# Attention operands kept by grid columns, and a third buffer for modulation weights

## The diff under test

Queries, keys and values are stored for each chunk of four grid rows by columns (column first, then row). A band of 32 columns is then one run of 128 elements inside the chunk, so bands overlap in place, keys need 512 elements for 512 tokens instead of 1024, and each block is copied by one instruction instead of four. TensorE reads queries and writes results as runs of 64. Where the denominators (ScalarE's logarithm) and the numerators (VectorE's product) are read from PSUM, latent blocks are read back in token order. The bias table is transposed on its way in. The room set free holds a third buffer for modulation chunks, and the order of loads on GpSimd's queue shifts by one chunk. Output weight 5 moves to the early loads.

```diff
-                L.QT[n], L.gs[n], L.KT[n] = LA.bf16(2560), LA.bf16(2560), LA.bf16(4608)
+                L.QT[n], L.gs[n], L.KT[n] = LA.bf16(2560), LA.bf16(2560), LA.bf16(2560)
...
+                if n == 0:
+                    spare = LA.f32(8192 - LA.off)
-            L.VT = [LA.bf16(1024) for _ in range(2)]
+            L.VT = [LA.bf16(512) for _ in range(2)]
...
-            L.wm = [yT_all[:, 6 + n, 0:2048].rearrange("p (k n) -> p k n", k=8) for n in range(2)]
+            L.wm = [v.rearrange("p (k n) -> p k n", k=8) for v in (yT_all[:, 6, 0:2048], yT_all[:, 7, 0:2048], spare[:, 0:1024].bitcast(BF16))]
...
+    def by_columns(v):
+        return v.rearrange("p (a r c) -> p a c r", r=4, c=64)
+    def from_columns(v):
+        return v.rearrange("p (a c r) -> p a r c", r=4, c=64)
+    def in_rows(v):
+        return v.rearrange("p (a r c) -> p a r c", r=4, c=64)
     def band(a, j):
-        return slice(512 * a + 128 * j, 512 * a + 128 * (j + 1))
+        return slice(256 * a + 4 * BANDS[j], 256 * a + 4 * BANDS[j] + 128)
...
     def at_o(hh, a, j):
-        return grid(banks[4 + hh])[:, 4 * (a % 2):4 * (a % 2) + 4, 16 * j:16 * j + 16]
+        c0 = 256 * (a % 2) + 64 * j
+        return banks[4 + hh][:, c0:c0 + 64]
...
-        return sg[f"wout{k}" if l == 1 or k >= 5 else f"wout_early{k}"]
+        return sg[f"wout{k}" if l == 1 or k >= 6 else f"wout_early{k}"]
...   TensorE: transposed values, scores
-                        ins = pe.transpose(out=..., in_=at_vtbuf(L, hp, b)[:, t * 128:(t + 1) * 128], identity=ident_b)
+                        cols = slice(128 * t, 128 * (t + 1)) if b == 4 else band(t // 4, t % 4)
+                        ins = pe.transpose(out=..., in_=at_vtbuf(L, hp, b)[:, cols], identity=ident_b)
...
-                                qs = grid(QT[hs, 256 * i:256 * (i + 1)])[:, :, 16 * j:16 * j + 16]
+                                qs = QT[hs, 256 * i + 64 * j:256 * i + 64 * (j + 1)]
...   ScalarE: value projections out of PSUM
-                        for j in range(4):
-                            ins = act.activation(out=banded(VT, j), in_=banded(bk, j), func=AF.Copy)
+                    if b < 4:
+                        VT, bk = VT.rearrange("p (a c r) -> p a c r", a=2, r=4), by_columns(bk)
+                    act.activation(out=VT, in_=bk, func=AF.Copy).then_inc(*sg["at_taken_act"].up(x))
...   ScalarE: denominators
-                    act.activation(out=rd[64 * hh:64 * hh + 64, :], in_=banks[4 + hh][64 - 64 * hh:128 - 64 * hh, :], func=AF.Ln)...
+                    out, den = rd[64 * hh:64 * hh + 64, :], banks[4 + hh][64 - 64 * hh:128 - 64 * hh, :]
+                    if m % 5:
+                        out, den = in_rows(out), from_columns(den)
+                    act.activation(out=out, in_=den, func=AF.Ln)...
...   VectorE: queries and keys out of PSUM, numerators
-                        ins = ts(L.QT[hp % 2][:, 512 * b:512 * (b + 1)], bk, 0.125, ALU.mult)
...
-                            for j in range(4):
-                                ins = dve.tensor_copy(out=banded(KT[:, 0:1024], j), in_=banded(bk, j))
+                    dst = (L.QT if w == "Q" else L.KT)[hp % 2][:, 512 * b:512 * (b + 1)]
+                    if b < 4:
+                        dst, bk = dst.rearrange("p (a c r) -> p a c r", a=2, r=4), by_columns(bk)
+                    ins = ts(dst, bk, 0.125, ALU.mult) if w == "Q" else dve.tensor_copy(out=dst, in_=bk)
...
-                    tt(num[hs, :], banks[4 + hh][hs, :], L.rd[hs, :], ALU.mult)...
+                    out, top, rd = num[hs, :], banks[4 + hh][hs, :], L.rd[hs, :]
+                    if m % 5:
+                        out, top, rd = in_rows(out), from_columns(top), in_rows(rd)
+                    tt(out, top, rd, ALU.mult)...
...   GpSimd's queue
-                    if i >= 2:
-                        q.wait_ge(*sg["at_x"].at(("M", i - 2)))
+                    if i >= 3:
+                        q.wait_ge(*sg["at_x"].at(("M", i - 3)))
...
-            modulation(0, 1, 2)
+            modulation(0, 1, 2, 3)
             weights(0)
-            modulation(3, 4, 5, 6, 7, 8)
+            modulation(4, 5, 6, 7, 8, 9)
             cached(2)
-            modulation(9, 10)
+            modulation(10, 11)
             weights(1)
-            modulation(11, 12, 13, 14, 15)
+            modulation(12, 13, 14, 15)
...
-            for k in range(5):
+            for k in range(6):
                 load_wout(pool, 0, k)
...   SyncE, after the stage
-                for k in range(5, 8):
+                for k in range(6, 8):
                     load_wout(sp, l, k)
```

More of the change, by code:

```diff
@@ L497, in at_taken @@
         return sg["at_taken_act" if x[0] in ("G", "N", "T") else "at_taken_dve"].at(x)
-    def grid(v):
-        return v.rearrange("p (r c) -> p r c", c=64)
-    def band(a, j):
-        return slice(512 * a + 128 * j, 512 * a + 128 * (j + 1))
[L507 to L512, removed]
+    def by_columns(v):
[4 more added lines that the diff above has]
+        return v.rearrange("p (a r c) -> p a r c", r=4, c=64)
+    def band(a, j):
+        return slice(256 * a + 4 * BANDS[j], 256 * a + 4 * BANDS[j] + 128)
     def at_o(hh, a, j):
-        return grid(banks[4 + hh])[:, 4 * (a % 2):4 * (a % 2) + 4, 16 * j:16 * j + 16]
+        c0 = 256 * (a % 2) + 64 * j
+        return banks[4 + hh][:, c0:c0 + 64]
     def stage_ends(p):
@@ L742, in X @@
                     for t in range(8 if b < 4 else 4):
-                        ins = pe.transpose(out=bk.bitcast(BF16)[:, t * 128:(t + 1) * 128], in_=at_vtbuf(L, hp, b)[:, t * 128:(t + 1) * 128], identity=ident_b)
+                        cols = slice(128 * t, 128 * (t + 1)) if b == 4 else band(t // 4, t % 4)
+                        ins = pe.transpose(out=bk.bitcast(BF16)[:, t * 128:(t + 1) * 128], in_=at_vtbuf(L, hp, b)[:, cols], identity=ident_b)
                     ins.then_inc(*sg["at_x"].up(x))
@@ L747, in X @@
                     q.wait_ge(*sg["at_silub"].at(0))
-                    q.wait_ge(*sg[f"wmod{x[1] % 2}"].at(x[1]))
-                    wm = L.wm[x[1] % 2]
+                    q.wait_ge(*sg[f"wmod{x[1] % 3}"].at(x[1]))
+                    wm = L.wm[x[1] % 3]
                     if x[1] in AT_GATES:
@@ L791, in S @@
                             for hh in range(2):
-                                hs, t0, k0 = slice(64 * hh, 64 * hh + 64), 2048 + 256 * seg, 4096 + 256 * seg + 128 * c
+                                hs, t0, k0 = slice(64 * hh, 64 * hh + 64), 2048 + 256 * seg, 2048 + 256 * seg + 128 * c
                                 ins = pe.matmul(banks[2 * hh + seg][:, 256 * c:256 * (c + 1)], lhsT=KT[hs, k0:k0 + 128], rhs=QT[hs, t0:t0 + 256], start=True, stop=True, tile_position=(64 * hh, 0))
@@ L1099, in X @@
                     VT, bk = at_vtbuf(L, hp, b), at_xbank(x)
-                    if b == 4:
-                        ins = act.activation(out=VT[:, 0:512], in_=bk, func=AF.Copy)
-                    else:
-                        for j in range(4):
-                            ins = act.activation(out=banded(VT, j), in_=banded(bk, j), func=AF.Copy)
-                    ins.then_inc(*sg["at_taken_act"].up(x))
+                    if b < 4:
+                        VT, bk = VT.rearrange("p (a c r) -> p a c r", a=2, r=4), by_columns(bk)
+                    act.activation(out=VT, in_=bk, func=AF.Copy).then_inc(*sg["at_taken_act"].up(x))
                 elif x[0] == "N":
@@ L1135, in D @@
                     q.wait_ge(*sg["at_pv"].at((n, hh)))
-                    act.activation(out=rd[64 * hh:64 * hh + 64, :], in_=banks[4 + hh][64 - 64 * hh:128 - 64 * hh, :], func=AF.Ln).then_inc(*sg["at_ln"].up((m, hh)))
+                    out, den = rd[64 * hh:64 * hh + 64, :], banks[4 + hh][64 - 64 * hh:128 - 64 * hh, :]
+                    if m % 5:
+                        out, den = in_rows(out), from_columns(den)
+                    act.activation(out=out, in_=den, func=AF.Ln).then_inc(*sg["at_ln"].up((m, hh)))
                 q.wait_ge(*sg["at_ln"].at((m, 1)))
@@ L1474, in X @@
                     q.wait_ge(*sg["at_x"].at(x))
-                    if w == "Q":
-                        ins = ts(L.QT[hp % 2][:, 512 * b:512 * (b + 1)], bk, 0.125, ALU.mult)
[L1477 to L1481, removed]
-                            for j in range(4):
-                                ins = dve.tensor_copy(out=banded(KT[:, 0:1024], j), in_=banded(bk, j))
+                    dst = (L.QT if w == "Q" else L.KT)[hp % 2][:, 512 * b:512 * (b + 1)]
+                    if b < 4:
+                        dst, bk = dst.rearrange("p (a c r) -> p a c r", a=2, r=4), by_columns(bk)
+                    ins = ts(dst, bk, 0.125, ALU.mult) if w == "Q" else dve.tensor_copy(out=dst, in_=bk)
                     ins.then_inc(*sg["at_taken_dve"].up(x))
@@ L1539, in Y @@
                     hs = slice(64 * hh, 64 * hh + 64)
-                    tt(num[hs, :], banks[4 + hh][hs, :], L.rd[hs, :], ALU.mult).then_inc(*sg["at_num"].up((m, hh)))
```

(12 more changed lines are left out.)

## What the kernel has to compute

```python
def neighbourhood_attention(q, k, v, k_ctx, v_ctx, rel_bias):   # 8 heads of 64, grid of 32 rows x 64 columns
    ...
    def row_block(args):
        r, q_r = args
        rs = jnp.clip(r - kh // 2, 0, rows - kh)                # 8 key rows
        k_blk = lax.dynamic_slice_in_dim(k_grid, rs, kh, axis=2)[:, :, :, col_idx]   # 4 bands of 32 columns
        v_blk = lax.dynamic_slice_in_dim(v_grid, rs, kh, axis=2)[:, :, :, col_idx]
        ...
        s_loc = jnp.einsum('bhjqd,bhkjnd->bhjqkn', qb, k_blk).astype(jnp.float32) * scale + bias
        s_loc = jnp.where(valid, s_loc, NEG_INF)
        s_ctx = jnp.einsum('bhjqd,bhcd->bhjqc', qb, k_ctx).astype(jnp.float32) * scale
        p = jax.nn.softmax(concatenate([s_loc, s_ctx]), axis=-1)
        ...
y = concatenate([o_a * silu(g_a), merge_heads(o_b) * silu(g_b)]) @ w_out
shift, scale, gate = split(silu(cond) @ w_mod + b_mod, 3)       # of each layer
```

## Baseline

| | |
|---|---|
| median of 3 executions | 1355.42 us (1353.98 to 1360.17) |
| profiled execution | 1353.57 us |
| its span on the slowest core (core 3) | 1352.0 us; the cores 1332.9 to 1352.0 us |
| busy: TensorE matmul / VectorE / ScalarE / GpSimd | 937.4 / 916.2 / 870.0 / 126.6 us |
| granted TensorE clock, core 3 | 0.875 |
| stretch 560 to 600 us (attention): TensorE / VectorE / ScalarE busy | 33.33 / 19.19 / 24.54 us of 40 |
| stretch 600 to 640 us: the same | 28.45 / 17.36 / 15.76 us of 40 |
| stretch 640 to 680 us: the same | 34.42 / 21.15 / 25.15 us of 40 |
| loads of modulation chunks by GpSimd's queue | 16 of 512 KB, median 7.1 us from issue to landing |

### One profiled run, no edit

One profiled execution on the slowest core, in us unless ns is written; L12 is line 12 of the kernel. 1 busy time (PEld: TensorE's weight loads), 2 busy tenths in 40 slices (PEclk: granted clock), 3 DMA queues, 4 the chain that ended last, 5 costly groups with the idle time before them and its releaser, 6 DMA issues.

```text
span 1352.0 us, 20374 instructions; the slowest of 8 cores (1332.9 to 1352.0 us)
## 1 busy us (share of the span) xinstructions
PE 937.4 (69%) x6481; PEld 447.9 (33%) x6481; DVE 916.2 (68%) x1449; ACT 870.0 (64%) x1302; POOL 126.6 (9%) x128
## 2 busy tenths in 40 slices
PE   1359967776775678886888769976765556750984
PEld 1234433343333334443444324432222222210331
DVE  2445768788788524454464556765999888998775
ACT  4577878697896715553756444457878888793322
POOL 0100101001010141011100110002022221010000
PEclk9998988798896889998999979998877778875898
DMA  9950123003011174658320567742122120007276
GB/s 297 239 102 5 15 26 31 14 1 44 2 19 22 15 135 45 83 90 95 59 33 1 157 138 236 229 153 21 15 20 20 19 20 1 5 0 264 94 209 227
DMA packets 111673, 108.17 MB, mean 80 GB/s; under 512 B 68880, under 2 KB 91600, under 8 KB 110800
## 3 DMA queue, kind: packets, MB, share of 16 engines
q0 software_dynamic: 79120, 29.37, 18.9%
q1 hardware_dynamic: 32448, 77.49, 17.6%
HBM read 108.39 MB, written 24.15 MB: 98 GB/s over the span
## 4 chain that ended last, share of the span: by engine, by line
DVE 28%; PE 27%; issue 17%; ACT 14%; DMA 10%; DVEq 1%; POOLq 1%; POOL 1%; SPq 0%; ACTq 0%
DVE phase L1267 11%; DVE phase L1259 8%; PE psum L769 7%; PE psum L865 5%; PE psum L589 5%; DVE phase L1270 4%; DMA y_all<-phase 3%; PE psum L638 3%; DMA phase<-w_mod 3%; ACT phase L1055 1%; DVE persist L1259 1%; ACT phase L1225 1%; ACT phase L1136 1%; ACT persist L954 1%; DMA phase<-xall 1%
## 5 line engine op out<-in xcount | busy, mean ns | idle before, releaser
L589 PE MATMUL psum<-persist 128*128 128x512 bf16 x1280 | 327.3, 409 | 121.1 <-ACT phase L1210 93.7
L1259 DVE TENSOR_TENSOR phase<-psum,phase 128x512 f32<-128x512 f32 (+4 forms) x228 | 154.3, 694 | 151.7 <-ACT phase L1138 60.7
L589 PEld LDWEIGHTS psum<-persist 128*128 128x128 bf16 x1280 | 129.3, 104 | 298.3 <-issue 181.5
L769 PE MATMUL psum<-persist 128*128 128x512 bf16 x640 | 157.9, 397 | 29.6 <-POOLq L1853 8.2
L865 PE MATMUL psum<-phase,persist 128*128 128x512 bf16 x640 | 154.2, 396 | 27.0 <-DVE phase L1259 27.0
L944 ACT ACTIVATE phase<-phase 128x1024 bf16<-128x1024 f32 x60 | 63.2, 1054 | 138.2 <-DVE phase L1259 129.7
L1267 DVE SCALAR_TENSOR_TENSOR phase<-phase,psum 128x128 f32<-128x128 f32 x304 | 105.2, 346 | 37.7 <-PE psum L674 6.5
L1267 DVE SCALAR_TENSOR_TENSOR phase<-psum,persist,phase 128x256 bf16<-128x256 f32 (+4 forms) x131 | 107.2, 862 | 12.3 <-ACT phase L1021 4.0
L1259 DVE TENSOR_TENSOR phase<-phase 128x2560 f32<-128x2560 f32 (+7 forms) x61 | 90.2, 1487 | 29.5 <-ACT phase L1225 26.2
L1267 DVE SCALAR_TENSOR_TENSOR phase<-phase 128x512 bf16<-128x512 f32 (+3 forms) x84 | 96.7, 1182 | 16.5 <-ACT phase L1202 12.1
L1123 ACT ACTIVATE phase<-phase 128x768 bf16<-128x768 f32 (+1 forms) x64 | 50.1, 789 | 88.7 <-DVE phase L1259 88.6
(11 more groups left out here) (140 smaller groups left out, 1404.5 us busy)
## 6 DMA issues: line engine op xcount, KB each, us to landing
phase<-xall SPq DMA_DIRECT2D x20, 1024.0 KB, 13.9
xres<-phase SPq DMA_DIRECT2D x10, 1024.0 KB, 8.5
phase<-xres SPq DMA_DIRECT2D x10, 1024.0 KB, 6.7
y_all<-phase SPq DMA_DIRECT2D x10, 1024.0 KB, 8.6
phase<-w_mod SPq DMA_DIRECT2D x8, 1024.0 KB, 16.9
persist<-w_in_e POOLq DMA_DIRECT2D x32, 256.0 KB, 9.0
persist<-w_mod POOLq DMA_DIRECT2D x16, 512.0 KB, 7.1
phase<-pm SPq DMA_DIRECT2D x4, 1280.0 KB, 7.7
```

The lines of the kernel that those rows point to most:

```text
L589: ins = pe.matmul(out, lhsT=w[:, k, c0:c0 + n], rhs=rhs_of(k), start=k == 0, stop=k == 7)
L769: ins = pe.matmul(bk, lhsT=w[:, k, c0:c0 + 128], rhs=hT_all[:, k, t0:t0 + 512], start=k == 0, stop=k == 7)
L1259: return dve.tensor_tensor(out=out, in0=in0, in1=in1, op=op)
```

## Timing with the edit

Change in run time: -1.1%.

The changed kernel took 1342.2 us as the median of 4 executions, beside 1357.8 us for the kernel before in the same comparison; the ratio is 0.9888, 95% interval 0.9845 to 0.993. The profiled execution took 1339.41 us.

A forecast was written before the change was run, and what follows sets the result against it. In the attention stage no engine is full; each step passes between TensorE, VectorE and ScalarE, with TensorE idling on copies or weights. Terms of 6, 6 and 2 us sum to 14 us saved: 1342 us, range 1331 to 1354.

The forecast's parts named there:

- a wait for modulation weights: Attention stage: TensorE's 8.0 us wait for chunk 11 shrinks to about 2 us with three buffers, taking 6 us off.
- shorter copies out of PSUM: Attention stage: single key and value copies save VectorE and ScalarE 16 and 10 us; a quarter of 26 counts, 6 us.
- an output weight loaded early: Attention stage's end: the 8.06 us wait covers two late blocks of output weights instead of three, saving 2 us.
- contiguous queries and results give TensorE nothing: Attention stage: contiguous queries and results do nothing for TensorE, whose 64-column products wait for their weight loads.
- The way to slower: Latent blocks' logarithm and product, reading PSUM strided, take twice the time: 41 us added, about 1382 us; chance slower 0.09.

## Review

### Why the prediction was right in its time, and wrong in terms of its sum

The forecast was 1342 us and the median 1342.2 us. The sum of 14 us was built of three terms: 6 us for a wait for modulation weights, 6 us for shorter copies out of PSUM, and 2 us for an output weight loaded early. Undone one at a time, they measured about 7.5, 9 and minus 2 us by the attention stage of the profiled executions, and 5.9, 12.2 and minus 0.8 us by the mean spans of the cores over several executions. So that the time agrees so closely is partly luck: a term that was too small and one of the wrong sign cancel.

**The main cause: fewer copies out of PSUM.** Keys and values now leave PSUM in one copy of 512 elements a block where four of 256 stood. With four copies of the old size put back, and all else left as changed, the attention stage grew from 307.8 to 316.9 us as a mean of the eight cores, 9.1 of the 15.2 us that the stage had won, and the ratio to the kernel before went from 0.9888 to 0.9974. The lengths of the new copies were forecast rightly, 0.688 us for keys and 0.586 for values. The old ones were not: the four key copies were taken as 1.67 us in a row, four times 0.417, but they overlap and take 1.42 us from the first start to the last end, as the four value copies take 1.2. So the engines lose 11.7 and 9.8 us, 21.5 together, and not 26. What was mis-sized more is the share of it that reaches the end: a quarter was assumed, and 9.1 to 12.2 of 21.5 us is about a half. That share came from no row. Both kinds of copy count: with only the keys' copies put back the stage grew by 4.5 us, with only the values' by 6.1 us. Whether one kind counts for more than its length isn't told apart by these runs, and why about half of the time reaches the end stays open.

**The second cause: chunk 11 of the modulation weights goes ahead of four weight loads.** TensorE had waited 6.7 us for it as a mean of the cores (8.0 us on the slowest), and now waits 1.1 us for chunk 12, which stands behind the same loads but is wanted a step later; 2 us had been left for that. With two buffers and the old order put back the wait is 6.2 us and the stage 7.5 us longer, ratio 0.9952; by whole spans the buffer is worth 5.9 us. The mechanism was right and the term of 6 us near. It left out what follows the wait, which the timeline of one core shows: after 8 us of idling the eight matmuls of one projection took 3.60 us, as they do in the kernel before, in place of 1.89, and the granted clock meanwhile was 0.50, the lower level of 1.2 GHz. Over the 40 us around it the clock was 0.89 as a mean of the cores, against 0.99 in the changed kernel. The Trainium skill, "TensorE: Matmul & The Clock Gate", section "What's actually happening", says that "the default state is throttled, and activity releases the throttle"; the trace agrees, 1.89 us a group before the idling and 3.60 after it. So this wait of 8 us cost TensorE some 2.2 us more: 1.7 on that projection (3.60 less 1.89), and 0.5 on the two short groups around it (0.82 and 1.09 us, against 0.53 and 0.86 in the changed kernel).

**The failed step: an output weight loaded early was to save 2 us.** It saves nothing; by the runs it costs some 1 to 2 us, which is near their spread. The 8.06 us in the chain of waits were taken for a wait, but they are the time from that load's issue to its landing; VectorE spent most of it on seven other blocks, which took 8.04 us, and waited 0.78 us, or 0.35 us as a mean of the cores, which is all that could be saved. From the first output product to the end the mean is 545.1 us before and after. In return the load, sent near the end of the attention stage, stands beside the stores of the new keys. With this load put back to where it was, ScalarE's wait for those stores fell from 7.3 to 4.4 us and the stage from 307.8 to 303.9 us; in all kernels with the early load the stretch from the last projection to the first output product is 2.2 us longer than in those without. That it is the traffic itself that delays the stores is argued, not shown. In the whole time this isn't told apart: the ratio with the load put back is 0.989, as with the change, and the spans give a cost of 0.8 us with a standard error of 1.1.

**The forecast that contiguous queries and results give TensorE nothing held.** With the copies, the buffers and the load all put back and only the new layout left, the time was 0.9998 of the kernel before. The products of 64 columns with the values are recorded at a mean of 195 ns before and 194 after (core 3). That they wait for their weight loads was given as the reason; no run tests it alone.

**The way to slower didn't come.** The logarithm and the product that end each block read PSUM at a stride of four elements, and took 0.592 and 0.689 us before and after. A slowdown to 1382 us had been priced on their taking twice the time.

### What to carry to other kernels

A transfer in the chain of waits is measured from its issue; before its length goes into a sum, look at whether the engine behind it was idle or had other work meanwhile, in that engine's own timeline. Measure a run of like instructions from its first start to its last end, not as a count times the length of one, as neighbours can overlap. When work moves between several engines in small steps, count instructions on each: here 96 fewer copies were worth 9 to 12 us though no engine was full. In a queue that runs in program order, what stands behind a wait for something else is late by that wait; here one more buffer paid by letting a load step over such a place.

### What the runs showed of the hardware

Copies out of PSUM cost by elements and by instruction, and not by the strides used here. VectorE took 0.417 us for 256 elements and 0.688 us for 512; if the time grows evenly, that is 1.06 ns an element and 0.146 us an instruction (twice 0.417, less 0.688). Part of the latter is hidden in a row: four copies of 256 took 1.42 us, 0.25 less than four times 0.417, and ScalarE's four took 1.2 us, 0.34 less than four times 0.384. The 0.688 us are with a stride of 64 elements in PSUM between neighbours, and a contiguous copy of 512 took 0.686. ScalarE's took 0.586 us strided and 0.588 contiguous. The groups by shape, before, 478 to 740 us, show the contiguous ones:

```profile
L1480 DVE CAST phase<-psum 128x512 bf16<-128x512 f32 x4 | 2.7, 686 | 3.6 <-PE psum L769 3.6
...
L1101 ACT ACTIVATE phase<-psum 128x512 bf16<-128x512 f32 x4 | 2.4, 588 | 12.5 <-PE psum L769 12.3
```

The Trainium skill, "VectorE: DVE Perf Modes", section "Mode 1× (REGULAR) — the baseline", says that in that mode fp32, odd strides and PSUM operands all work, because nothing is packed; that the 0.688 and 0.686 us are alike agrees with it.
